# A transformer-layer kernel on one core: attention bias moved to VectorE, router chain reordered, first and last steps in pieces, spare products in TensorE's waits

### What does this kernel compute?

```python
# layer 0
x = x + mlstm_mixer(rms_norm(x, mlstm_norm), mlstm_w_in, ...)      # w_in: 1024 x 3080
x = x + swiglu(rms_norm(x, ffn_norm), w_gate, w_up, w_down)        # 1024 x 3584
# layer 1: 16 maps of 64 dims, in 8 pairs; values of 128 dims
logits = q @ k.T * scale + bias            # bias by distance, per map; causal
p = softmax(logits)                        # per map
o = (p[:, 0] - lam * p[:, 1]) @ v          # per pair
o = rms_norm(o, subln, 1e-5) * (1 - lam_init)
x = x + o @ diff_w_out
# experts
top_logit, top_expert = top_k(rms_norm(x) @ w_router + b_router, 2)
x = x + sum over the two of softmax(top_logit) * swiglu_expert(rms_norm(x))
out = rms_norm(x, final_norm)
```

### What does the change do?

- Start: x tile 1 is squared on VectorE; x is turned and scaled in one product with diag(1/rms) in place of a scaling pass and a transpose; the first 1 MB half is loaded and split in two pieces.
- Attention core: the bias product is gone from TensorE. VectorE adds the bias while it takes the extreme (`tensor_tensor_reduce`) and leaves the biased logits in SBUF, in three buffers; the query blocks are kept in reverse order and turned back in the copy of the transposed weights; the normalisation by the first map's sum is folded into the output norm.
- Router: the equality masks in one operation; `pick` for expert 0 is made before the low parts of tile 1; the hi products of the gather start before the low parts are there.
- `keep_busy(n, bank)`: products whose result nobody reads, at six places in TensorE's program.
- End: one branch around the overflow loop; the table for the square root is loaded ahead of it; squares follow each combined piece; the two tiles are finished on two engines and stored as four pieces.

```diff
+            def keep_busy(n, bank):
+                for _ in range(n):
+                    pe.matmul(ps[:, bank, 0:T], ident[:, :], spare, start=True, stop=True)
...
-            transpose_xs(0, 0)
+            keep_busy(8, 6)
+            pe.wait_ge(diag_ready, 1)
+            for i in range(4):
+                for c in (2 * i, 2 * i + 1):
+                    for t in range(NT):
+                        mm = pe.matmul(ps[:, T_BANKS[0][i], o:o + P], x[:, t, c * P:(c + 1) * P], diag[:, t, :], ...)
...
 def logits(i):
-                    pe.wait_ge(exp_ready, i - 2)
+                    pe.wait_ge(max_ready, i - 2)
-                    pe.matmul(o, anti[:, :], bias[:, 2 * h + m, (1 - t) * P:T], start=True, stop=False)
-                    mm = pe.matmul(o, qz[...], kt[...], start=False, stop=True)
+                    mm = pe.matmul(ps[...], qz[...], kt[...], start=True, stop=True)
...
                 turn_a(i)
+                if i + 2 >= len(units):
+                    keep_busy(2, 6)
+            pe.matmul(ps[:, 5, 0:2 * DH], anti[:, :], tot[:, 0, :], ...).then_inc(tot_done, 1)
             values(len(units) - 1)
-            transpose_xs(4, 2)
+            keep_busy(6, 6)
+            transpose_xs(4, 1)
...
 # VectorE, row_max(i)
-                dve.tensor_reduce(nmx[:, i % 3, :], lg2, AX_X, ALU.min).then_inc(max_ready, 1)
+                for m in range(2):
+                    ins = dve.tensor_tensor_reduce(out=ex[i % 3][:, m, 0:klen], in0=ps[...], in1=bias[...],
+                                                   op0=ALU.add, op1=ALU.min, ..., accum_out=nmx[:, i % 3, m:m + 1])
+                ins.then_inc(max_ready, 1)
 # VectorE, mix(i)
-                own(dve.reciprocal(sm[:, j, 2:4], sm[:, j, 0:2]))
-                own(dve.tensor_tensor(sm[:, j, 4:5], sm[:, j, 3:4], lam[:, 5:6], ALU.mult))
-                own(dve.tensor_scalar(aw[:, j, 0:klen], ex[:, j, 0, 0:klen], sm[:, j, 2:3], None, ALU.mult))
+                own(dve.reciprocal(sm[:, j, 0:1], tot[:, 1, r:r + 1]))
+                own(dve.tensor_scalar(sm[:, j, 1:2], sm[:, j, 0:1], tot[:, 0, r:r + 1], lam[:, 5:6], ALU.mult, ALU.mult))
                 dve.scalar_tensor_tensor(out=aw[...], in0=ex map 1, scalar=..., in1=ex map 0, ...)
...
 # router, TensorE
             mm.then_inc(router_done, 1)
+            keep_busy(1, 7)
...
             mm.then_inc(lcol_done, 1)
+            keep_busy(4, 7)
...
-            pe.wait_ge(xn_ready, NT)
+            keep_busy(3, 7)
 def gather(p):
+                pe.wait_ge(xn_h, NT)
+                        if xn is xn_lo and nh == 0:
+                            pe.wait_ge(xn_ready, t + 1)
...
 # end, ScalarE
+            act.preload_act_table(ACT.Sqrt)
-            with act.Fori(0, OVERFLOW_PASSES) as j:
-                with act.If(over > j):
+            with act.If(over > 0):
+                with act.Fori(0, OVERFLOW_PASSES) as j:
...
-            act.preload_act_table(ACT.Sqrt)
...
+            for nh in range(2):
+                act.activation(xs[:, 0, c], xs[:, 0, c], ACT.Copy, scale=small[:, S_RSTD:S_RSTD + 1]).then_inc(fin_scaled, 1)
+                act.dma_start(out_v[:, 0, c], xs[:, 0, c]).then_inc(out_stored, 16)
```

More of the change, by code:

```diff
@@ L162, in bass_hybrid @@
         g_a = sb("g_a", [ML_H, T])
-        g_max = sb("g_max", [ML_H, T])
+        g_top = sb("g_top", [P, T])
+        g_max = g_top[0:ML_H, :]
         g_m = sb("g_m", [ML_H, T])
@@ L178, in bass_hybrid @@
         bias = sb("bias", [P, DMAPS, T])
-        ex = gate_act[:, :, :].rearrange("p i (m k) -> p i m k", m=2)
+        ex = [b.rearrange("p (m k) -> p m k", m=2) for b in (gate_act[:, 0, :], gate_act[:, 1, :], hid[:, 0, :])]
         aw = sb("aw", [P, 2, T])
@@ L356, in bass_hybrid @@
         x_rows = sem("x_rows")
+        first_landed = sem("first_landed")
+        first_hi = sem("first_hi")
+        first_lo = sem("first_lo")
+        fin_scaled = sem("fin_scaled")
         fin_ready = sem("fin_ready")
+        fin_weighted = sem("fin_weighted")
         block = ctx.enter_context(nc.Block())
@@ L407, in slabs @@
                     for hh in range(2):
-                        load(s + 2 * n + hh, 0, wide(w, 4 * hh, n * NW))
+                        if s + 2 * n + hh:
+                            load(s + 2 * n + hh, 0, wide(w, 4 * hh, n * NW))
             def gate_up(s, q, wg, wu, f):
@@ L434, in _ @@
                 sp.dma_start(x[:, t, :], x_in[:, t, :]).then_inc(x_landed[t], 16)
+            for i, landed in enumerate((first_landed, raw_landed[0])):
+                sp.dma_start(raw[:, 0, i * D:(i + 1) * D].rearrange("p (k n) -> p k n", k=2),
+                             wide(A["mlstm_w_in"][0], 0, 0)[:, 2 * i:2 * i + 2, :]).then_inc(landed, 16)
             slabs(HALF_Q, A["mlstm_w_in"][0], 6)
@@ L479, in _ @@
             over = sp.value_load(route[0:1, 0:1], min_val=0, max_val=OVERFLOW_PASSES)
-            with sp.Fori(0, OVERFLOW_PASSES) as j:
-                with sp.If(over > j):
+            with sp.If(over > 0):
+                with sp.Fori(0, OVERFLOW_PASSES) as j:
                     e = sp.value_load(route[0:1, bass.ds(j + 1, 1)], min_val=0, max_val=NE - 1)
                     swiglu(*pass_base(None, j), *expert_weights(e))
[L484 to L488, removed]
+            sp.nop()
+            for nh in range(2):
+                c = slice(nh * NW, (nh + 1) * NW)
+                sp.wait_ge(fin_ready, nh + 1)
+                sp.dma_start(out_v[:, 1, c], xs[:, 1, c]).then_inc(out_stored, 16)
+            sp.wait_ge(out_stored, 16 * 4)
         @block.gpsimd
@@ L604, in three @@
                 return pe.matmul(out_ap, s_lo, m_hi, start=False, stop=stop)
+            spare = ones[:, :].unsqueeze(1).to_broadcast([P, NT, P])
+            def keep_busy(n, bank):
+                for _ in range(n):
+                    pe.matmul(ps[:, bank, 0:T], ident[:, :], spare, start=True, stop=True)
             def half(s, q, k):
-                pe.wait_ge(lo_ready, at(s, q) + 1)
+                if s:
+                    pe.wait_ge(lo_ready, at(s, q) + 1)
                 slot = s % SPLIT_SLOTS
@@ L765, in _, with first_part, second_part @@
             pe.transpose(ps[:, 7, 0:KC], mnorm_rows[:, :], ident[0:KC, 0:KC]).then_inc(col_t, 1)
-            transpose_xs(0, 0)
-            pe.wait_ge(col_ready, 1)
-            columns_by_tokens(HALF_Q, [4, 5, 6, 7], xt_wait(0))
+            keep_busy(8, 6)
[3 more added lines that the diff above has]
+                    for t in range(NT):
+                        o = (c % 2) * T + t * P
+                        mm = pe.matmul(ps[:, T_BANKS[0][i], o:o + P], x[:, t, c * P:(c + 1) * P], diag[:, t, :],
+                                       start=True, stop=True)
+                mm.then_inc(t_done, 1)
+            pe.wait_ge(col_ready, 1)
+            def first_part():
+                pe.wait_ge(xt_ready, 1)
+                pe.wait_ge(first_lo, 1)
+            def second_part():
+                pe.wait_ge(xt_ready, 2)
+                pe.wait_ge(lo_ready, 1)
+            columns_by_tokens(HALF_Q, [4, 5, 6, 7],
+                              inserts={0: first_part, 2: second_part, 4: lambda: pe.wait_ge(xt_ready, 3),
+                                       6: lambda: pe.wait_ge(xt_ready, 4)})
             pe.wait_ge(prm_landed, 16 * PRM_LOADS)
@@ L997, in _ @@
             over = pe.value_load(route[0:1, 0:1], min_val=0, max_val=OVERFLOW_PASSES)
-            with pe.Fori(0, OVERFLOW_PASSES) as j:
-                with pe.If(over > j):
+            with pe.If(over > 0):
+                with pe.Fori(0, OVERFLOW_PASSES) as j:
                     gather(j + 2)
@@ L1089, in _ @@
             act.preload_act_table(ACT.Sqrt)
[L1090 to L1093, removed]
+            act.wait_ge(x_landed[0], 16)
+            act.activation(xs[:, 0, :], x[:, 0, :], ACT.Square, accum_out=small[:, S_SQ:S_SQ + 1]).then_inc(ss_ready, 1)
             root(0)
+            act.wait_ge(first_landed, 16)
+            act.activation(w_hi[:, 0, 0:D], raw[:, 0, 0:D], ACT.Copy).then_inc(first_hi, 1)
             act.wait_ge(col_ready, 1)
-            hi(0)
-            evac_xt(0, C_MNORM, (0, 1))
+            evac_xt(0, C_MNORM, (0,))
+            act.wait_ge(raw_landed[0], 16)
+            act.activation(w_hi[:, 0, D:HALF], raw[:, 0, D:HALF], ACT.Copy).then_inc(hi_ready, 1)
+            evac_xt(0, C_MNORM, (1, 2, 3))
             hi(1)
-            evac_xt(0, C_MNORM, (2, 3))
             hi(2)
@@ L1225, in _ @@
                 act.wait_ge(max_ready, i + 1)
-                if i >= 2:
-                    act.wait_ge(a_ready, i - 1)
+                r = (i % 2) * DH + i // 2
                 for m in range(2):
-                    ins = act.activation(ex[:, i % 2, m, 0:klen], ps[:, 4 + i % 3, m * T:m * T + klen], ACT.Exp,
-                                         scale=-1.0, bias=nmx[:, i % 3, m:m + 1], accum_out=sm[:, i % 2, m:m + 1])
+                    e = ex[i % 3][:, m, 0:klen]
```

(98 more changed lines are left out.)

83 lines of the change are left out of this document (46 added, 37 removed).

### What does the profiler show before the change?

The page is one execution under the profiler, slowest core; times in us unless marked ns, Lnnn a source line. Parts: engine busy times, 40 slices in busy tenths (PEclk is TensorE's granted clock), DMA queues, the critical chain, the costliest instruction groups (busy, mean ns, idle before and its releaser), DMA issues.

```text
span 1495.7 us, 19198 instructions
## 1 busy us (share of the span) xinstructions
PE 1447.6 (97%) x6900; PEld 1203.7 (80%) x6900; DVE 1149.0 (77%) x913; ACT 964.2 (64%) x832; POOL 63.4 (4%) x78
## 2 busy tenths in 40 slices
PE   6999999999998899999999999999999999999996
PEld 6878888888987678888888888888888888888884
DVE  5755545545747788888888888888888888889996
ACT  4565343343446567777777777777777777777774
POOL 3020000000000230000000000000000000002000
PEclk9999999999998999999999999999999999999998
DMA  9448555554551589999999999999999999998991
GB/s 317 142 158 320 197 196 170 195 193 146 195 169 36 181 299 397 396 394 385 374 374 386 375 373 391 369 373 393 366 377 386 378 377 380 373 378 314 395 387 74
DMA packets 189768, 451.77 MB, mean 302 GB/s; under 512 B 7526, under 2 KB 7606, under 8 KB 189473
## 3 DMA queue, kind: packets, MB, share of 16 engines
q1 hardware_dynamic: 184800, 432.04, 79.1%
q0 software_dynamic: 4912, 19.20, 3.4%
q10 hardware_dynamic: 16, 0.00, 0.0%
HBM read 440.17 MB, written 11.04 MB: 302 GB/s over the span
## 4 chain that ended last, share of the span: by engine, by line
PE 93%; DVE 3%; ACT 2%; issue 1%; DMA 1%; DVEq 0%; ACTq 0%; SPq 0%
PE ps L602 30%; PE ps L604 29%; PE ps L603 29%; PE ps L731 2%; ACT w_hi L1028 1%; DVE xt_lo L1379 1%; DMA raw<-in_mlstm_w_in 1%; PE ps L870 0%; PE ps L869 0%; DVE w_lo L1358 0%; PE ps L947 0%; PE ps L649 0%; PE ps L891 0%; ACT xt_hi L1048 0%; PE ps L934 0%
## 5 line engine op out<-in xcount | busy, mean ns | idle before, releaser
L1358 DVE TENSOR_TENSOR w_lo<-raw,w_hi 128x2048 fp32r<-128x2048 f32 x407 | 927.9, 2292 | 222.8 <-ACT w_hi L1028 222.0
L1028 ACT ACTIVATE w_hi<-raw 128x2048 fp32r<-128x2048 f32 x407 | 780.3, 1918 | 280.2 <-PE ps L604 273.9
L602 PE MATMUL ps<-w_hi,xt_hi 128*128 128x512 f32 x1280 | 506.0, 395 | 2.1 <-DVE xt_lo L1379 0.8
L604 PE MATMUL ps<-w_hi,xt_lo 128*128 128x512 f32 x1280 | 499.0, 390 | 0.0
L603 PE MATMUL ps<-w_lo,xt_hi 128*128 128x512 f32 x1280 | 498.5, 389 | 0.0
L602 PEld LDWEIGHTS ps<-w_hi,xt_hi 128*128 128x128 f32 x1280 | 240.3, 188 | 55.5 <-DVE w_lo L1358 3.2
L604 PEld LDWEIGHTS ps<-w_hi,xt_lo 128*128 128x128 f32 x1280 | 240.2, 188 | 51.1
L603 PEld LDWEIGHTS ps<-w_lo,xt_hi 128*128 128x128 f32 x1280 | 240.5, 188 | 47.6
L602 PE MATMUL ps<-w_hi,hid_t_hi 128*128 128x512 f32 x560 | 220.5, 394 | 2.2 <-DVE hid_t_lo L1396 1.6
L604 PE MATMUL ps<-w_hi,hid_t_lo 128*128 128x512 f32 x560 | 218.4, 390 | 0.0
L603 PE MATMUL ps<-w_lo,hid_t_hi 128*128 128x512 f32 x560 | 218.0, 389 | 0.0
(11 more groups left out here) (270 smaller groups left out, 686.3 us busy)
## 6 DMA issues: line engine op xcount, KB each, us to landing
raw<-in_moe_w_down SPq DMA_DIRECT2D x112, 1024.0 KB, 7.5
raw<-in_moe_w_up SPq DMA_DIRECT2D x111, 1024.0 KB, 7.6
raw<-in_moe_w_gate SPq DMA_DIRECT2D x110, 1024.0 KB, 7.7
raw<-in_ffn_w_gate SPq DMA_DIRECT2D x14, 1024.0 KB, 5.1
raw<-in_ffn_w_up SPq DMA_DIRECT2D x14, 1024.0 KB, 5.0
raw<-in_ffn_w_down SPq DMA_DIRECT2D x14, 1024.0 KB, 4.8
raw<-in_mlstm_w_in SPq DMA_DIRECT2D x12, 1024.0 KB, 13.3
raw<-in_diff_w_in SPq DMA_DIRECT2D x12, 1024.0 KB, 5.2
```

The source lines that it names most:

```text
L602: pe.matmul(out_ap, s_hi, m_hi, start=start, stop=False)
L604: return pe.matmul(out_ap, s_lo, m_hi, start=False, stop=stop)
L1028: act.activation(w_hi[:, s % SPLIT_SLOTS, :], src, ACT.Copy).then_inc(hi_ready, 1)
L1358: dve.tensor_tensor(w_lo[:, ring, :], src, w_hi[:, ring, :].bitcast(F32), ALU.subtract)\
```

### What were the times without the change?

| what | value |
| --- | --- |
| profiled execution, its own time | 1497.51 us |
| its span in the trace | 1495.7 us |
| TensorE busy | 1447.6 us (97%) |
| VectorE busy / ScalarE busy | 1149.0 us (77%) / 964.2 us (64%) |
| chain that ended last, share of TensorE | 93% |
| 600 to 1440 us: TensorE busy, clock, DMA | 838.90 of 840 us, 1.00, 378 GB/s |
| 2 to 15 us: TensorE busy, clock | 3.83 us, 1.00 |
| 15 to 19 us: TensorE busy, clock | 3.59 us, 0.57 |
| 440 to 460 us: TensorE / VectorE busy, clock | 19.13 / 14.23 us, 1.00 |
| 460 to 480 us: TensorE / VectorE busy, clock | 13.60 / 14.03 us, 0.82 |
| 474 to 480 us: TensorE busy, clock | 2.05 us, 0.50 |
| 508 to 520 us: TensorE busy, clock | 5.20 us, 0.87 |
| 520 to 525 us: TensorE busy, clock | 4.39 us, 0.62 |

### What was predicted before the run?

The prediction took TensorE to bound the kernel, busy 838.90 of 840 us in the experts. Its terms, 5 + 4 + 1.5 + 4 + 2.5 = 17 us, discounted to 15, gave 1482.5 us, range 1477 to 1489.

### Did it help?

The kernel now needs 0.88% less time.

The changed kernel takes 1485.49 us (median of six, 1482.49 to 1485.96) against 1495.61 us for the kernel before measured beside it; the ratio on record is 0.9912, 95% interval 0.9896 to 0.9928, so 0.9% faster (the two medians alone are 10.1 us, or 0.7%, apart). The profiled execution took 1485.91 us, its span is 1484.1 us, against a span of 1495.7 us before: 11.6 us less.

A forecast was written before the change was run, and what follows sets the result against it.

The forecast's parts named there:

- The attention core: Attention core: bias products leave TensorE (about 11 us of its time), VectorE's work stays as it was; counted as 4 us.
- 1.5 us for the clock: Behind the attention core: filled waits lift the clock from 0.50 for its last products and the transposes; 1.5 us.
- a pass of about 418 ns: Attention core: VectorE's 32 passes with the bias take 13.4 us, replacing an 8.8 us reduction and 5.1 us scaling.
- TensorE stops being the limit, VectorE becomes it: Attention core: once the bias products go, VectorE instead of TensorE limits the core; gain counted as 4 us.
- The feared fall of the clock inside the core: Attention core: TensorE pauses, clock halves, bias passes cost double; core grows about 15 us, kernel 1500 us; chance of slower 0.02.
- The start: Kernel start: first product near 10 us instead of 15.41, then TensorE waits for the next half's load; 5 us.
- The router: Router: 2.39 us of low parts partly leaves the chain, gather products run nearly twice as fast, fewer mask operations; 4 us.
- The end: Kernel end: table load and most of 2.01 us leave the chain, VectorE gains a pass, last store shorter; 2.5 us.
- time taken from the chain ahead of them or behind them should reach the end: Around the experts: time saved before or after them shortens the kernel, provided the weight stream keeps up.
- a discount of 2 us: Whole kernel: the sum of 17 us was discounted to 15 for spare products that run late.

### Why was the prediction right in its time, and where its steps missed?

**The main cause.** The kernel got 0.9% faster (1485.49 us, 1495.61 us before) because TensorE has less to do in the attention core, and because short stretches of waiting and of half clock ahead of and behind the experts went away: 6.6 us in the attention core and its end, 3.7 us at the start, 3.6 us in the router, 3.9 us at the end of the kernel. The largest part is the core's new form, with the bias added by VectorE instead of TensorE: with the old form put back alone, the kernel took 1489.57 us and the core's stretch 53.05 us instead of 47.84.

**The attention core** was forecast at 4 us, with 1.5 us for the clock behind it; 6.6 us came. Taking the bias product from TensorE and giving VectorE a pass of about 418 ns was sized well: the 32 passes took 10.1 us and their accumulator reads 2.7 us, 12.8 us against 13.4 forecast. The step "TensorE stops being the limit, VectorE becomes it" was right for a part of the core only: a pair of units fell from 3.8 to 2.9 us, with TensorE busy 18.50 and VectorE 17.96 of 20 us; the chain of waits still runs along TensorE up to 454 us, and only from there, until 461 us, through ScalarE's and VectorE's steps. The core's new form alone is worth 5.2 us (53.05 against 47.84), more than its term of 4; the 1.5 us for the clock were right, as with the old form put back and the spare products kept the stretch still took 1.4 us less than before (53.05 against 54.47). The feared fall of the clock inside the core didn't come: it stayed at 1.00.

**The start** was forecast at 5 us, with the first product near 10 us; it came at 12.43 us, and the lead was 3.7 us at the mLSTM values. The sum left out that the scaling by the diagonal is itself 32 products (3.73 us), which TensorE must finish before the projection, and that they wait for the spare products (those whose result nobody reads) until 8.94 us, 1.1 us longer than for the diagonal. With those spare products left out alone, the scaling took 6.57 us and the projection began at 14.23 us; yet the mLSTM values (59.20 us) and the kernel's ratio to the one before (0.9911, 0.9912 with them) came out the same, so at the start the spare products won nothing that lasts.

**The router** was forecast at 4 us; 3.6 us came. Without any spare products the router's chain took 10.4 us instead of 8.6, at a clock of 0.65 over 7 us of it instead of 1.00, so 1.8 us of it is the clock and the other half the shorter chain. **The end** was forecast at 2.5 us and brought 3.9 us: the load of the square root's table and most of the 2.01 us before it were to leave the chain, and the squares came 1.9 us sooner; VectorE's pass ahead of the mean took 0.4 us back; and the end came 3.3 us behind the last store's issue instead of 5.8, so that the smaller store alone brought as much as was forecast for all of it.

**The step that failed** is the first one: "time taken from the chain ahead of them or behind them should reach the end". The lead was 12.7 us when expert 0 began and 7.7 us when the last expert was done. The prediction saw that TensorE is the limit over the experts and took it for granted at their first halves (the 1 MB pieces in which the weights come, each split into a high and a low part). There VectorE is. The kernel before let VectorE make the low part of half 2 and do the gate steps (the two experts' shares for each token) while it waited for the gather of expert 0's rows. The reordered router puts both behind the gather, ahead of the low part of half 3, and the gate steps fall just when GpSimd scales the rows. VectorE's steps on two elements a row took up to 1.01 us instead of 0.16; half 3 was begun 8.9 us behind the first product instead of 5.1, TensorE waited 2.75 us for it, and the clock was 0.57 over the next 4 us. Of the 5.0 us, 4.4 were lost by expert 0's first hidden rows. With GpSimd's scaling held back alone, these steps took 1.7 us instead of 3.9, the waits fell to 0.8 us in sum, and the loss from 5.0 to 1.6 us (954.9 us against 953.3 before and 958.3 after). With half 3 moved ahead of the gate steps alone it fell to 1.6 us as well. With the gate steps also moved behind the loop over the first seven experts, nothing was lost in those seven, but a wait of 2.22 us appeared in the last expert instead, and the loss was 3.3 us. So the order in VectorE's queue and GpSimd's pass act together: either mended alone removes most of it. The forecast was 1482.5 us in a range of 1477 to 1489, and 1485.49 us came. The changed places won 17.8 us in the traces, against 17 forecast; 6.1 us were lost again (5.0 in the experts; 1.1 behind the mLSTM core, by chance), against a discount of 2 us that was made for late spare products. That the total fell so near is in part luck: the core and the end won more than their terms, the start less, and the loss in the experts wasn't foreseen.

**What stays open.** No kernel with both mended, the order kept free of the gate steps and GpSimd's pass held back, was run. The 1.1 us lost behind the mLSTM core, where the clock was 0.57 from 100 to 108 us, comes and goes between executions of the same code (367.4 to 368.5 us for that stretch); what decides it wasn't shown. The same goes for expert 0: a wait of 2.75 us left the clock at 1.00 in one kernel and at 0.57 in another, and expert 0's hidden rows came 1.4 us later for it, so a part of the 5.0 us is chance. By their times alone the kernel after, the one with half 3 moved and the one with GpSimd's scaling held back can't be told apart with certainty (ratios 0.9912, 0.9899 and 0.9900, intervals of 0.0016 to 0.0019 either way); the finding on them rests on one trace each.

### What carries over to other kernels?

A lead won ahead of a long stretch bound by TensorE is only kept if the engines that feed it have their first pieces ready; follow the lead from event to event through both traces, and the place where it shrinks names the new limit. When small steps on VectorE are moved, look at what GpSimd does at that time, and at which half of the weights stands behind them in VectorE's queue. Spare products pay where they fit into a wait that would end at half clock; in a queue in order they also delay what stands behind them, so size them to the wait. Here they were worth 1.6 us at the end of the attention core and 1.8 us in the router, and nothing at the start.

### What did the runs show of the hardware?

- VectorE's small steps were held up by GpSimd: a pass over 128x2 elements took 1.01 us while GpSimd scaled 128x1024 rows in SBUF, and 0.16 us when that pass ran later; the neighbour, a reciprocal, took 0.17 us in both. The Trainium skill, page "SBUF — State Buffer", section "SBUF: two separate sides", says that VectorE and GpSimd share one pair of ports, which one of them holds for a whole instruction when VectorE's instruction is in a 2-port mode or reads two inputs from SBUF. That GpSimd's pass lengthens some of VectorE's steps agrees. A hold for a whole instruction doesn't show: GpSimd's second pass is recorded from 518.33 us for 2.84 us, and the step of 0.85 us, which reads two inputs from SBUF, began at 518.60 us and ended inside it. There the measurement decides.
- The scaling products at the start took 3.73 us behind spare products and 6.57 us without, although the granted clock is recorded as 1.00 in both. There, only the products' own pace shows the difference; what set it wasn't shown.
- A table load of 1.28 us and one branch in place of three tests in a loop took the squares at the end from 5.27 to 3.38 us behind the last result; the parts weren't tried apart.
